# Hybrid decoder layer on 8 cores: edge columns of the FFN's convolution in one batch a quarter, the norm's steps in separate blocks, two blocks ahead of the down-projection

## The diff under test

1. The first two columns of a quarter leave the blocks. `tap`, `conv`, `silu` and the product work on columns 2 to 511 only. The last two columns of a quarter and its own first two are copied from PSUM into a new tile `edge` by the one copy that follows each tap (`both_ends`; in quarter 3, which had no such copy, the first two alone).
2. In the last block of a quarter, DVE computes the three taps of the two edge columns for all 44 channel groups at once (`edge_sums`, six instructions of 128x88, ahead of that block's `conv`), ACT their silu (`edge_silu`), DVE their product (`edge_gate`).
3. `conv` has four instructions a block: second tap of both halves, then third tap of both.
4. Quarter 0's `hh` matmuls of both halves share a bank, and ACT copies it once (DVE's two copies go).
5. Squares are in blocks 3 and 12, scaling in 4 and 13, transposes in 6, 7, 15, 16.
6. Two blocks of the next quarter stand ahead of a down-projection. Its chunks go in the order 1, 2, 3, 0 (chunk 0 holds the edge columns), and its first 19 matmuls wait for block 18's product only.

```diff
-    SQ_AT = {2: (0, 1), 12: (2, 3)}
-    TR_AT = {3: 0, 4: 1, 13: 2, 14: 3}
+    SQ_AT = {3: (0, 1), 12: (2, 3)}
+    NO_AT = {fc + 1: cs for fc, cs in SQ_AT.items()}
+    TR_AT = {6: 0, 7: 1, 15: 2, 16: 3}
+    D_ORDER = (1, 2, 3, 0)
+    F_AHEAD = 2
...
-        F_STEPS.insert(F_STEPS.index(("fc", qi + 1, 0)) + 1 if qi + 1 < NQ else len(F_STEPS), ("dn", qi, 0))
+        F_STEPS.insert(F_STEPS.index(("fc", qi + 1, F_AHEAD - 1)) + 1 if qi + 1 < NQ else len(F_STEPS), ("dn", qi, 0))
...
 (ffn_pe)
+            if c4 == D_ORDER[-1]:
+                q.wait_ge(*f_ea[qi])
...
+                    if c4 == D_ORDER[0] and half == 0 and fc >= NFC - 3:
+                        q.wait_ge(*f_ac(qi, fc))
...
-                q.wait_ge(*f_ac(qi, NFC - 1))
+                q.wait_ge(*f_ac(qi, NFC - 4))
...
 (ffn_act, tap)
+            if qi == 0:
+                ins = e.activation(out=edge[:, fc::NFC, 0:2], in_=ringB["hh", fc][:, 0:4].rearrange("p (g t) -> p g t", g=2), func=AF.Copy)
+                f_hc.done(ins._wait_ge(*p_hh[fc]), fc)
...
-                ins = e.activation(out=cA2[s][:, :], in_=m[:, :], func=AF.Identity, bias=cb[:, col:col + 1], scale=cw[:, 3 * col:3 * col + 1])
+                ins = e.activation(out=cA2[s][:, 2:512], in_=m[:, 2:512], func=AF.Identity, bias=cb[:, col:col + 1], scale=cw[:, 3 * col:3 * col + 1])
                 ins._wait_ge(*p_up[qi, fc, gv])
-                if qi + 1 < NQ:
-                    ins = e.activation(out=hal[(qi + 1) % 2][:, 2 * col:2 * col + 2], in_=m[:, 510:512], func=AF.Copy)
-                f_c0.done(ins, (qi, fc, gv))
+                n = 2 if qi + 1 < NQ else 1
+                at = edge[:, col, 4 * qi + 2:4 * qi + 2 + 2 * n].rearrange("p (a t) -> p a t", t=2)
+                f_c0.done(e.activation(out=at, in_=both_ends(m, n), func=AF.Copy), (qi, fc, gv))
+
+        def edge_silu(qi):
+            f_es.done(e.activation(out=ebB[:, 0:NFC, :], in_=ebA[:, 0:NFC, :], func=AF.Silu)._wait_ge(*f_ec[qi]), qi)
...
 (ffn_dve)
+        def edge_sums(qi):
+            q.wait_ge(*f_c0[qi, NFC - 1, 1])
+            if qi == 0:
+                q.wait_ge(*f_hc[NFC - 1])
+            f_et.done(e.tensor_tensor(out=ebA[:, :, :], in0=edges(qi, 2), in1=taps(0), op=ALU.mult), (qi, 0))
+            f_et.done(e.tensor_tensor(out=ebB[:, :, :], in0=edges(qi, 1), in1=taps(1), op=ALU.mult), (qi, 1))
+            q.wait_ge(*f_et[qi, 1])
+            f_et.done(e.tensor_tensor(out=ebA[:, :, :], in0=ebA[:, :, :], in1=ebB[:, :, :], op=ALU.add), (qi, 2))
...
+        def edge_gate(qi):
+            if qi > 0:
+                q.wait_ge(*p_dn[last_down(qi - 1)])
+            ins = e.tensor_tensor(out=actT[:, :, 0:2], in0=ebB[:, 0:NFC, :], in1=ebA[:, NFC:44, :], op=ALU.mult)
+            f_ea.done(ins._wait_ge(*f_es[qi]), qi)
...
+            for gv in range(2):
+                a, b, m, w = parts(gv)
+                ins = e.scalar_tensor_tensor(out=b[:, 2:512], in0=m[:, 1:511], scalar=cw[:, w + 1:w + 2], in1=a[:, 2:512], op0=ALU.mult, op1=ALU.add)
+                f_c1.done(ins._wait_ge(*f_c0[qi, fc, gv]), (qi, fc, gv))
+            for gv in range(2):
+                a, b, m, w = parts(gv)
+                ins = e.scalar_tensor_tensor(out=a[:, 2:512], in0=m[:, 0:510], scalar=cw[:, w + 2:w + 3], in1=b[:, 2:512], op0=ALU.mult, op1=ALU.add)
+                f_cv.done(ins._wait_ge(*f_c1[qi, fc, gv]), (qi, fc, gv))
...
             if kind == "fc":
+                if fc == NFC - 1:
+                    edge_sums(qi)
                 conv(qi, fc)
+                if fc == NFC - 1:
+                    edge_gate(qi)
```

More of the change, by code:

```diff
@@ L290, in build_program @@
     u2T = [sb("u2T%d" % i, [128, 8, 514], BF16) for i in range(2)]
-    hal = [sb("hal%d" % i, [128, 88]) for i in range(2)]
+    ebA = sb("ebA", [128, 44, 2])
+    ebB = sb("ebB", [128, 44, 2])
     st2_all = sb("st2", [128, 8])
@@ L308, in build_program @@
     cB = [sb("cB%d" % i, [128, 512]) for i in range(2)]
+    edge = sb("edge", [128, 44, 16])
     print("[mem] FFN pass free bytes/partition:", nc.sbuf_bytes_remaining)
@@ L1617, in build_program @@
             H_ORDER += [("n", 5 + 4 * qi + c) for c in range(4)]
-        H_ORDER += [("d", 1 + 4 * qi + c) for c in range(4)]
+        H_ORDER += [("d", 1 + 4 * qi + c) for c in D_ORDER]
     H_AT = {k: i for i, k in enumerate(H_ORDER)}
@@ L1641, in f_last, with taps, both_ends, edges @@
         return f_ac(n // NFC, n % NFC) if n >= 0 else None
+    def taps(j):
+        return cw[:, :].rearrange("p (c j) -> p c j", j=3)[:, :, j:j + 1].to_broadcast([128, 44, 2])
+    def both_ends(m, n):
+        v = m[:, 0:2]
+        return bass.AP(v.tensor, v.offset, [v.ap[0], [510, n], [1, 2]])
+    def edges(qi, first):
+        return edge[:, :, 4 * qi + first:4 * qi + first + 2]
     F_STEPS = [("fc", qi, fc) for qi in range(NQ) for fc in range(NFC)]
     for qi in range(NQ):
-        F_STEPS.insert(F_STEPS.index(("fc", qi + 1, 0)) + 1 if qi + 1 < NQ else len(F_STEPS), ("dn", qi, 0))
+        F_STEPS.insert(F_STEPS.index(("fc", qi + 1, F_AHEAD - 1)) + 1 if qi + 1 < NQ else len(F_STEPS), ("dn", qi, 0))
+    def last_down(qi):
+        return 1 + 4 * qi + D_ORDER[-1], 1
     def block_before(qi, fc):
@@ L1665, in up @@
                 if qi == 0:
-                    bh = ringB.take(q, ("hh", fc, gv), (f_hc, (fc, gv)))
+                    if gv == 0:
+                        bh = ringB.take(q, ("hh", fc), (f_hc, fc))
                     for dk in range(8):
-                        ins = e.matmul(bh[:, 510:512], wu[fc][:, dk, wo:wo + 128], u[:, dk, 0:2], start=(dk == 0), stop=(dk == 7))
-                    p_hh.done(ins, (fc, gv))
+                        ins = e.matmul(bh[:, 2 * gv:2 * gv + 2], wu[fc][:, dk, wo:wo + 128], u[:, dk, 0:2], start=(dk == 0), stop=(dk == 7))
+                    if gv == 1:
+                        p_hh.done(ins, fc)
                 bm = ringB.take(q, ("up", qi, fc, gv), (f_cv, (qi, fc, gv)))
@@ L1693, in ffn_pe @@
             else:
-                q.wait_ge(*f_ac(qi, NFC - 1))
+                q.wait_ge(*f_ac(qi, NFC - 4))
                 if qi == 0:
                     q.wait_ge(*ld_wd["end"])
-                for c4 in range(4):
+                for c4 in D_ORDER:
                     down(qi, c4)
@@ L1765, in norm @@
             f_ut.done(ins._wait_ge(*f_rs[ci]), ci)
+        def edge_sums(qi):
[6 more added lines that the diff above has]
+            f_et.done(e.tensor_tensor(out=ebA[:, :, :], in0=ebA[:, :, :], in1=ebB[:, :, :], op=ALU.add), (qi, 2))
+            q.wait_ge(*f_et[qi, 2])
+            f_et.done(e.tensor_tensor(out=ebB[:, :, :], in0=edges(qi, 0), in1=taps(2), op=ALU.mult), (qi, 3))
+            q.wait_ge(*f_et[qi, 3])
+            f_et.done(e.tensor_tensor(out=ebA[:, :, :], in0=ebA[:, :, :], in1=ebB[:, :, :], op=ALU.add), (qi, 4))
+            bias = cb[:, 0:44].unsqueeze(2).to_broadcast([128, 44, 2])
+            f_ec.done(e.tensor_tensor(out=ebA[:, :, :], in0=ebA[:, :, :], in1=bias, op=ALU.add)._wait_ge(*f_et[qi, 4]), qi)
@@ L1767, in conv, with parts @@
+        def edge_gate(qi):
[3 more added lines that the diff above has]
+            f_ea.done(ins._wait_ge(*f_es[qi]), qi)
         def conv(qi, fc):
[L1768 removed]
+            def parts(gv):
                 s = gv + 2 * ((qi * NFC + fc) % 2)
                 col = fc + NFC * gv
[L1771 to L1784 removed]
@@ L1788, in gate @@
             q.wait_ge(*f_cv[0, fc, 1])
-            f_a0.done(e.tensor_tensor(out=actT[:, fc, :], in0=cB2[s][:, :], in1=cA2[s + 1][:, :], op=ALU.mult)._wait_ge(*f_si[0, fc]), (0, fc))
+            f_a0.done(e.tensor_tensor(out=actT[:, fc, 2:512], in0=cB2[s][:, 2:512], in1=cA2[s + 1][:, 2:512], op=ALU.mult)._wait_ge(*f_si[0, fc]), (0, fc))
         def out(ci):
@@ L1806, in ffn_dve @@
                     gate(before[1])
-                if qi + 1 < NQ and fc in SQ_AT:
-                    for c in SQ_AT[fc]:
+                if qi + 1 < NQ and fc in NO_AT:
+                    for c in NO_AT[fc]:
                         norm(5 + 4 * qi + c)
             else:
-                for c4 in range(4):
+                for c4 in D_ORDER:
                     out(1 + 4 * qi + c4)
@@ L1824, in ffn_pool @@
                 q.wait_ge(*f_cv[qi, fc, 1])
-                f_ap.done(e.tensor_tensor(out=actT[:, fc, :], in0=cB2[s][:, :], in1=cA2[s + 1][:, :], op=ALU.mult)._wait_ge(*f_si[qi, fc]), (qi, fc))
+                f_ap.done(e.tensor_tensor(out=actT[:, fc, 2:512], in0=cB2[s][:, 2:512], in1=cA2[s + 1][:, 2:512], op=ALU.mult)._wait_ge(*f_si[qi, fc]), (qi, fc))
         pass_end(e, q, "pool", 2)
```

26 lines of the change are left out of this document (7 added, 19 removed).

## The computation

```python
def conv_ffn(u, w_up, conv_w, conv_b, w_down):
    hid = u @ w_up
    hid = (hid * conv_w[0] + shift_right(hid, 1) * conv_w[1]
           + shift_right(hid, 2) * conv_w[2] + conv_b)
    gate, val = jnp.split(hid, 2, axis=-1)
    return (jax.nn.silu(gate) * val) @ w_down
```

## The kernel as it stood

| | us |
|---|---|
| median of 3 runs (2875.47 to 2876.13) | 2876.07 |
| the profiled execution | 2876.98 |
| its span, slowest core (core 7; the others 2853.9 to 2873.2) | 2875.4 |
| first up-projection of the FFN pass (2288.15) to the span's end | 587.3 |

### Its profile

How to read it: one execution, slowest core, us unless ns; L and a number is a source line. 1 busy time by engine, 2 the same in 40 slices (tenths; PEclk the granted TensorE clock), 3 DMA queues, 4 the chain that set the end, 5 groups by cost and what they waited for, 6 DMA issues and landing times.

```text
span 2875.4 us, 85670 instructions; the slowest of 8 cores (2853.9 to 2875.4 us)
## 1 busy us (share of the span) xinstructions
...
## 2 busy tenths in 40 slices
...
DMA packets 56922, 119.54 MB, mean 42 GB/s; under 512 B 6816, under 2 KB 30368, under 8 KB 56544
## 3 DMA queue, kind: packets, MB, share of 16 engines
...
## 4 chain that ended last, share of the span: by engine, by line
PE 41%; DVE 22%; ACT 21%; issue 11%; DMA 3%; POOL 1%; POOLq 1%; SPq 0%; DVEq 0%; ACTq 0%
PE pb L531 12%; PE pcq L564 7%; PE pcq L1680 4%; PE pb L542 2%; DVE NL L956 2%; ACT xsq L745 2%; PE pb L1225 2%; PE pb L1680 2%; PE pb L1294 2%; ACT NL L818 2%; PE pbf L514 1%; DVE hd L1777 1%; DVE cB L1777 1%; PE pbf L582 1%; POOL wu L1194 1%
## 5 line engine op out<-in xcount | busy, mean ns | idle before, releaser
L531 PE MATMUL pb<-uT,w_in_bf 128*128 128x256 bf16 (+2 forms) x1872 | 357.4, 351 | 47.5 <-ACT lwbuf L756 33.2
L531 PEld LDWEIGHTS pb<-uT,w_in_bf 128*128 128x128 bf16 x1872 | 187.5, 107 | 199.7 <-issue 105.7
L765 ACT ACTIVATE tmp<-pb,pc 128x256 f32<-128x256 f32 (+2 forms) x234 | 132.1, 568 | 247.6 <-PE pb L531 246.5
L967 DVE TENSOR_TENSOR TT<-pcq,TT 128x512 bf16<-128x512 f32 x325 | 209.3, 683 | 96.8 <-PE pcq L564 96.0
L564 PE MATMUL pcq<-NL 64*64 64x64 bf16 x9360 | 224.4, 207 | 44.1 <-DVE S L995 21.8
L564 PEld LDWEIGHTS pcq<-NL 64*64 64x64 bf16 x9360 | 200.2, 122 | 106.8 <-issue 100.5
L1062 POOL COPY carry<-tmp 128x1 f32<-128x1 f32 x234 | 43.5, 186 | 842.9 <-ACT tmp L765 842.2
L1672 PE MATMUL pcq<-u2T,wu 128*128 128x512 bf16 x936 | 220.0, 388 | 15.9 <-DVE hal L1775 12.3
L564 PE MATMUL pcq<-TT,NL 64*64 64x64 bf16 x5200 | 153.0, 208 | 84.1 <-ACT NL L818 43.8
L818 ACT ACTIVATE NL<-pcq 128x512 bf16<-128x512 f32 x325 | 190.3, 598 | 7.3 <-PE pcq L564 5.9
L564 PEld LDWEIGHTS pcq<-TT,NL 64*64 64x64 bf16 x5200 | 129.9, 123 | 119.5 <-issue 107.2
...
## 6 DMA issues: line engine op xcount, KB each, us to landing
...
wu<-w_up POOLq DMA_DIRECT2D x176, 64.0 KB, 3.5
...
```

The costliest lines, as they stand in the source:

```text
L531: ins = e.matmul(b[:, 0:W], w_in[:, dk, cc * 128:(cc + 1) * 128], uT[:, dk, 0:W], start=(dk == 0), stop=(dk == 7))
L765: ins = e.activation(out=tmp[z % 2][:, 1:W + 1], in_=ringP["pj", t, cc][:, 0:W], func=AF.Copy, scale=pc[:, MU + cc:MU + cc + 1])
L967: ins = e.tensor_tensor(out=TT[x][n][:, :, :], in0=two(ringC["T", ch, lev]), in1=TT[x][o][:, :, :], op=ALU.add)
```

## Timing with the edit

Faster: a run takes 2.7% less time than it did.

The changed kernel takes 2801.02 us (median of 4 runs, 2795.88 to 2869.48), beside 2876.1 for the kernel before on the same chip. The ratio is 0.9732, with an interval of 0.9713 to 0.9752; the run of 2869.48, in which one die had a lower clock, is not in it, and the median of the other three is 2799.14. The forecast was 2806, in a range of 2792 to 2830. The profiled execution took 2802.9, its slowest core 2801.4.

A forecast was written before the change was run, and what follows sets the result against it. Bound: the ACT-POOL ring, 3.54 us a block in quarters 1 to 3, and the tap-DVE ring, 4.50, in quarter 0. Gains 19.0, 16.6, 15.8, 22.4 less 3.8 give 70.0: 2876.98 - 70.0 - 0.9 = 2806 us, range 2792 to 2830.

The forecast's parts named there:

- The block in quarters 1 to 3: Blocks of quarters 1 to 3: without small DVE instructions held by POOL, taps come 3.54 us apart, a gain of 0.64.
- The ring as the bound: Quarters 1 to 3: ACT to POOL to ACT, 3.54 us a block, sets the pace, above PE's 3.45.
- Quarter 0: Blocks of quarter 0: the ring of tap, DVE's conv and product stays but shortens, 4.50 us for 5.33.
- The norm: ACT's squares and table loads stay in the ring, 3.96 us a pair; scaling fits DVE's slack in quarters 1 and 2.
- PE no longer stands at a transpose: Quarters 1 and 2: with DVE's scaling one block back, PE's wait at the norm's transposes goes.
- The slow restarts of down-projections 1 and 2: PE, idle for 3.5 us before the down-projection, restarts slowly: 1.8 us taken each, between 0 and 1.8.
- The edge batch: Six DVE instructions at a quarter's end: 2.7 us, 2.0 in quarter 0; last conv starts 4.4 us after its tap.
- The waits inside down-projections 0 and 3: PE waits for block 21's product: 1.4 us in down-projection 0, 4.0 in 3, there with 1.8 more.
- rivals 2 and 3: POOL's product waits for DVE: one instruction, 2842 us (0.19 shared with rival 4), or the whole conv, 2890 us (0.03).
- rival 4: A small batch part, such as ACT's four-column copy, is dear: 2806 to 2836 us; 0.19 shared with POOL losing its port.
- rival 1: The norm is hidden too, ACT making up 3.96 us a pair: 2780 to 2796 us; chance 0.12.
- The sign that the prediction named for rival 1: In the changed kernel's timeline, PE never waiting for a bank would speak for the norm being hidden.

The follow-up runs named there:

- edge_only: Kernel before with only the edge columns in one batch a quarter; 35.2 us less than before, ratio 0.9878.
- small_sbuf: Changed kernel plus four one-column DVE instructions a block in quarters 1 to 3, both inputs in SBUF; FFN pass 9.2 us longer than the changed kernel.
- small_psum: Changed kernel plus four one-column DVE instructions a block in quarters 1 to 3, first input in PSUM; FFN pass 2.3 us longer than the changed kernel.
- ring_split: Changed kernel with only the tap's value half waiting for the product of block n-2; FFN pass 20.8 us less than changed, ratio to before 0.9654.

## Afterwards

### Why the forecast came true, step by step

- **The block in quarters 1 to 3: right in size, and its cause half shown.** 3.54 was forecast, 3.53 measured, by the ring that was named, ACT to POOL to ACT. That the block is shorter because of the batch is shown by edge_only (taps 3.52 to 3.53 us apart). The hold by POOL is shown by small_sbuf beside small_psum. That hold and small instructions alone make 3.66 to 3.79 in quarters 1 and 2 and 3.52 in quarter 3, not 4.18; the rest lies, by the rows, in the waits for the small instructions' results, which no run tried.
- **The ring as the bound: right with the norm, wrong without.** In the blocks of quarter 3 PE's own pace set the time. The interval came to 107.4 for 110.0; of the 2.6, 1.8 is the slow restart of down-projection 2 that did not come.
- **Quarter 0: right.** 4.42 for 4.50, hence 20.4 for a gain of 19.0.
- **The norm: the step that failed is "PE no longer stands at a transpose".** It stood 1.10 and 3.55 us in each of quarters 1 and 2. The scalings met POOL's products and were held, 3.54 us for 2.48, which the sum had at nothing. The Trainium skill (SBUF — State Buffer, "Who interferes with whom") says that a DVE instruction with two SBUF inputs contends with a GpSimd instruction that reads SBUF. The trace agrees, by the 1.06 us. The hold is nearly all of the first wait, but not of the second: PE reached that transpose at 2488.75 and the scaling began at 2489.70, behind a conv that waited for ACT's squares, so some 2.5 us would be left without it (an estimate from these rows). Against the forecast the waits cost nothing, since the taps behind were set by the ring of ACT and POOL: 123.99 for 124.1.
- **The slow restarts of down-projections 1 and 2: missed by the same step.** PE lost its time at the transposes, came late, and started 6.88 us after the last tap (6.6 was forecast) without having been idle. That the two are so near is luck: the bank was free at about 6.6, as forecast (DVE's third tap of the gate half begins at 2521.52 and lasts 0.74, and 0.1 for handing over, an estimate), but it was PE that came last. Each interval holds 1.7 to 1.8 less for it: 122.80 for 124.5.
- **The edge batch: right.** 2.77 us for 2.7, conv 4.44 after the tap for 4.4. The hold was 1.09 us, between its bounds of 0 and 1.27, and on the third instruction, not the first: 1.34 us for 0.25. Without it, in quarter 0, the batch took 1.67 us for 2.0.
- **The waits inside down-projections 0 and 3: right.** 1.03 for 1.4; 4.50 for 4.0, with a slow start behind it (6.81 for 5.12 us). The 0.46 ahead of down-projection 0 is the wait for its bank, which the sum has in the start: 5.5 us after the last tap for 5.9.
- **The rivals.** No product took more than 1.29 us beside four long instructions: the per-partition scalar in SBUF does not count as a second input, and rivals 2 and 3 fall. ACT's copy of four columns takes 0.16 to 0.19 us, that of two columns took 0.16 to 0.18: rival 4 falls. The norm stayed in the ring, 6.09 and 4.93 us, against rival 1; with ring_split's shorter ring most of it is hidden. The sign that the prediction named for rival 1 came all the same: in the blocks of quarters 1 to 3 PE waits for no bank on the profiled core: in quarters 1 and 2 it had lost its lead at the transposes, in quarter 3 it set the pace. So that sign could not tell rival 1 from the forecast.

The forecast's sum is 5 us short, of which the restarts that did not come are 3.5 and quarter 0 is 1.3; PE's pace in quarter 3 gave 0.8 more, and the last down-projection took 0.7 longer.
